# Routing gates in two rounded four-byte parts, two tokens' one-hots at a time

### What does this kernel compute?

```python
def peer_ffn(xn, w_query, sub_keys, expert_down, expert_up):
    ...
    idx = jnp.take_along_axis(cand_i, best_pos, axis=-1)   # 16 heads x 16 picks of 128 * 128 experts
    gates = jax.nn.softmax(best_s, axis=-1)
    ...
    def block(args):
        xb, ib, gb = args
        u = expert_down[ib]
        act = jax.nn.gelu(jnp.einsum('tkd,td->tk', u, xb).astype(f32))
        vv = expert_up[ib]
        return jnp.einsum('tk,tkd->td', (gb * act).astype(vv.dtype), vv)
```

### What was edited?

The gate is split into two parts instead of three, both held in the four-byte rounded type that the main products use, and so are the one-hots. A group is two tokens instead of four, and there are two groups per block: one behind the first half of the block's products, one behind the second. The number of blocks that carry gates stays at 64; the products per token go from three to two, all of 128 columns.

```diff
 
         i_t, j_t = (place(n, [P, T], 1024 * k) for k, n in enumerate(("i_t", "j_t")))
 
-        gate_t = place("gate_t", [P, T, 3], 2048, BF16)
-        HOTS = 4
-        hot_i = place("hot_i", [P, HOTS, P], 3584, BF16)
-        hot_j = place("hot_j", [P, HOTS, 3, P], 3584 + 256 * HOTS, BF16)
-        assert 3584 + 1024 * HOTS <= X_AT
+        gate_t = place("gate_t", [P, T, 2], 2048, F32R)
+        HOTS = 2
+        hot_i = place("hot_i", [P, HOTS, P], 4096, F32R)
+        hot_j = place("hot_j", [P, HOTS, 2, P], 4096 + 512 * HOTS, F32R)
+        assert 4096 + 1536 * HOTS <= X_AT
         RING_AT = X_AT + 32768
         W_AT = RING_AT + 40960
         assert base + W_AT + 131072 <= nc.sbuf_usable_end, (base, nc.sbuf_usable_end)
...
-        gate_rest = place("gate_rest", [P, T], R_AT + 10240)
...
 
         def gated_before(j):
 
-            return HOTS * min(max(j - GATE0, 0), GROUPS)
+            return min(2 * HOTS * max(j - GATE0, 0), T)
 
         hg_h = place("hg_h", [P, 4, T], X_AT, F32R)
         hg_l = place("hg_l", [P, 4, T], X_AT + 4096, F32R)
...
             V.tensor_copy(i_t[:], ps[:, 4, 0:T])
             V.tensor_copy(j_t[:], ps[:, 5, 0:T])
             V.tensor_copy(gate_t[:, :, 0], ps[:, 6, 0:T]).then_inc(gate_split, 1)
-            for part in range(2):
-
-                dve.wait_ge(gate_split, 2 * part + 1)
-                V.tensor_tensor(gate_rest[:], gate_rest[:] if part else ps[:, 6, 0:T],
-                                gate_t[:, :, part], ALU.subtract).then_inc(gate_split, 1)
-                dve.wait_ge(gate_split, 2 * part + 2)
-                V.tensor_copy(gate_t[:, :, part + 1], gate_rest[:])\
-                    .then_inc(gate_split if part == 0 else routed, 1)
+            dve.wait_ge(gate_split, 1)
+            V.tensor_tensor(gate_t[:, :, 1], ps[:, 6, 0:T], gate_t[:, :, 0].bitcast(F32),
+                            ALU.subtract).then_inc(routed, 1)
             dve.wait_ge(routed, 1)
 
             def one_hots(m):
...
                 for n in range(HOTS):
                     t = HOTS * m + n
                     ins = V.scalar_tensor_tensor(
-                        out=hot_j[:, n], in0=iota_ps.unsqueeze(1).to_broadcast([P, 3, P]),
+                        out=hot_j[:, n], in0=iota_ps.unsqueeze(1).to_broadcast([P, 2, P]),
                         scalar=j_t[:, t:t + 1],
-                        in1=gate_t[:, t, :].unsqueeze(2).to_broadcast([P, 3, P]),
+                        in1=gate_t[:, t, :].bitcast(F32).unsqueeze(2).to_broadcast([P, 2, P]),
                         op0=ALU.is_equal, op1=ALU.mult)
                 ins.then_inc(hot_done, 1)
 
...
             def gate_tokens(m):
 
                 dve.wait_ge(gmat_done, m + 1)
-                j = GATE0 + m + 1
+                j = GATE0 + m // 2 + 1
                 dve.wait_ge(free_a, 67 + j)
-                gates = ps[:, 4 + m % 2, :].rearrange("p (t j) -> p t j", j=P)
+                gates = ps[:, 4 + m % 2, 0:HOTS * P].rearrange("p (t j) -> p t j", j=P)
                 v = gm[:, 0:j, tokens_of(m)].rearrange("p j t -> p t j")
                 chain.inc(V.tensor_tensor(v, gates[:, :, 0:j], v, ALU.mult))
                 v = gm[:, j:NKEY, tokens_of(m)].rearrange("p j t -> p t j")
...
 
 
             one_hots(0)
-            for m in range(GROUPS):
-                block_sums(GATE0 + m)
-                if m + 1 < GROUPS:
-                    one_hots(m + 1)
-                if m:
-                    gate_block(GATE0 + m)
-                gate_tokens(m)
-            for j in range(GATE0 + GROUPS, NKEY):
+            one_hots(1)
+            for b in range(GROUPS // 2):
+                block_sums(GATE0 + b)
+                if 2 * b + 2 < GROUPS:
+                    one_hots(2 * b + 2)
+                if b:
+                    gate_block(GATE0 + b)
+                gate_tokens(2 * b)
+                if 2 * b + 3 < GROUPS:
+                    one_hots(2 * b + 3)
+                gate_tokens(2 * b + 1)
+            for j in range(GATE0 + GROUPS // 2, NKEY):
                 if j == NKEY - 1:
                     hidden_lo(0, 0)
                     hidden_lo(0, 1)
...
                          stop=False)
                 return M.matmul(t_bank(b_), w_l, xh[:, i_, :], start=False, stop=last)
 
-            def t_block(i, k0, bank, wide=True):
-
+            def t_block(i, k0, bank, wide=True, between=None):
 
                 for half in range(2):
                     k = k0 + half
+                    if half and between:
+                        between()
                     for j in range(8):
                         if j % 4 == 0:
                             ready(i, k, j // 4)
...
 
             r0 = ROUND0["peer_down"]
 
-            def down_blocks(i, after_block=None, wide=False, summed=False):
+            def down_blocks(i, gates_at=None, wide=False, summed=False):
                 for j in range(4):
                     if summed:
                         pe.wait_ge(down_summed, i * 4 + (j - 3 - GATE0))
                     else:
                         pe.wait_ge(free_a, i * 4 + (67 + j - 3))
-                    t_block(i * 2 + (r0 + j // 2), 2 * (j % 2), j, wide=wide)
-                    if after_block:
-                        after_block(i, j)
+                    t_block(i * 2 + (r0 + j // 2), 2 * (j % 2), j, wide,
+                            (lambda j=j: gates_at(i, j, 0)) if gates_at else None)
+                    if gates_at:
+                        gates_at(i, j, 1)
 
             for j in range(4):
                 t_block(r0 + j // 2, 2 * (j % 2), j, wide=False)
...
             with pe.Fori(8, GATE0 // 4) as i:
                 down_blocks(i)
 
-            def gates_of(i, j):
-
-                m = i * 4 + (j - GATE0)
+            def gates_of(i, j, half):
+
+                m = i * 8 + (2 * (j - GATE0) + half)
                 pe.wait_ge(hot_done, m + 1)
                 if not isinstance(m, int) or m >= 2:
 
                     pe.wait_ge(gated_done, m - 1)
                 for n in range(HOTS):
-                    for part in range(3):
-                        ins = plain(ps[:, 4 + j % 2, n * P:(n + 1) * P], hot_i[:, n, :],
-                                    hot_j[:, n, part, :], part == 0, part == 2)
+                    for part in range(2):
+                        ins = plain(ps[:, 4 + half, n * P:(n + 1) * P], hot_i[:, n, :],
+                                    hot_j[:, n, part, :], part == 0, part == 1)
                 ins.then_inc(gmat_done, 1)
 
             pe.wait_ge(routed, 1)
             g0 = GATE0 // 4
             down_blocks(g0, gates_of, True)
-            with pe.Fori(g0 + 1, g0 + GROUPS // 4) as i:
+            with pe.Fori(g0 + 1, g0 + GROUPS // 8) as i:
                 down_blocks(i, gates_of, True, True)
-            with pe.Fori(g0 + GROUPS // 4, 32) as i:
+            with pe.Fori(g0 + GROUPS // 8, 32) as i:
                 down_blocks(i, None, True, True)
 
             def up_piece(i, k, half, first=False, last=False):
...
```

### What did one profiled run look like?

How to read it: one execution, slowest core, us unless ns; L and a number is a source line. 1 busy time by engine, 2 the same in 40 slices (tenths; PEclk the granted TensorE clock), 3 DMA queues, 4 the chain that set the end, 5 groups by cost and what they waited for, 6 DMA issues and landing times.

```text
span 3259.4 us, 53398 instructions
## 1 busy us (share of the span) xinstructions
PE 3193.3 (98%) x17508; PEld 2740.3 (84%) x17508; DVE 1290.1 (40%) x2294; ACT 1497.5 (46%) x2060; POOL 2873.8 (88%) x2172
## 2 busy tenths in 40 slices
PE   8989899999999999999999999999999999999999
PEld 7768788888888877788878999988888888888887
DVE  5477144444300023656622370477783211122111
ACT  5734454444444455534443345333333555555554
POOL 7887889999899977987788888888888999999998
PEclk9999999999999999999999999999999999999999
DMA  6444555555566654554455555555555655556555
GB/s 227 168 142 140 184 174 187 190 189 188 192 203 193 196 171 143 182 172 156 145 185 196 175 177 186 172 166 167 167 167 180 213 192 189 192 193 193 193 193 180
DMA packets 160781, 588.32 MB, mean 180 GB/s; under 512 B 18064, under 2 KB 18320, under 8 KB 159664
## 3 DMA queue, kind: packets, MB, share of 16 engines
q1 hardware_dynamic: 158336, 572.59, 53.8%
q10 hardware_dynamic: 2352, 14.45, 1.3%
HBM read 582.78 MB, written 4.19 MB: 180 GB/s over the span
## 4 chain that ended last, share of the span: by engine, by line
PE 63%; issue 1%; DVE 1%; ACT 0%; POOL 0%; ACTq 0%; DVEq 0%; POOLq 0%
PE ps L1877 14%; PE ps L1879 14%; PE ps L1878 14%; PE ps L1886 11%; PE ps L1888 6%; PE ps L1968 3%; POOL lo L482 0%; PE ps L1963 0%; PE ps L2243 0%; PE ps L2025 0%; DVE hx L1360 0%; DVE xx L1047 0%; ACT hi L509 0%; DVE hx_end L1853 0%; ACT g L844 0%
## 5 line engine op out<-in xcount | busy, mean ns | idle before, releaser
L482 POOL TENSOR_TENSOR lo<-raw,hi 128x512 fp32r<-128x512 f32 x2168 | 2873.6, 1341 | 375.9 <-ACT hi L509 134.1
L509 ACT ACTIVATE hi<-raw 128x1024 fp32r<-128x1024 f32 x1084 | 1131.3, 1059 | 927.6 <-DMA raw<-in_stream 427.3
L1886 PE MATMUL ps<-xx,hi 128*128 128x512 f32 x3520 | 1246.3, 397 | 12.7 <-POOL lo L482 8.9
L1888 PE MATMUL ps<-xx,lo 128*128 128x256 f32 x3520 | 986.9, 280 | 0.0
L1886 PEld LDWEIGHTS ps<-xx,hi 128*128 128x128 f32 x3520 | 662.0, 188 | 163.5 <-POOL lo L482 6.8
L1888 PEld LDWEIGHTS ps<-xx,lo 128*128 128x128 f32 x3520 | 668.0, 190 | 0.2
L1877 PE MATMUL ps<-hi,hg_h 128*128 128x512 f32 x1024 | 399.6, 390 | 0.0
L1879 PE MATMUL ps<-hi,hg_l 128*128 128x512 f32 x1024 | 399.5, 390 | 0.0
L1878 PE MATMUL ps<-lo,hg_h 128*128 128x512 f32 x1024 | 399.2, 390 | 0.0
L1877 PE MATMUL ps<-hi,xx 128*128 128x512 f32 x608 | 245.6, 404 | 13.2 <-POOL lo L482 12.8
L1879 PE MATMUL ps<-hi,xx 128*128 128x512 f32 x608 | 238.8, 393 | 0.0
(11 more groups left out here) (324 smaller groups left out, 3618.4 us busy)
## 6 DMA issues: line engine op xcount, KB each, us to landing
raw<-in_stream SPq DMA_DIRECT2D x1084, 512.0 KB, 3.3
gbc<-in_gains ACTq DMA_DIRECT2D x3, 1024.0 KB, 4.9
hx<-in_x SPq DMA_DIRECT2D x4, 512.0 KB, 8.4
wg<-in_w_gates ACTq DMA_DIRECT2D x1, 2048.0 KB, 8.7
bias<-in_rpb ACTq DMA_DIRECT2D x1, 2048.0 KB, 8.2
spill<-hx ACTq DMA_DIRECT2D x1, 2048.0 KB, 12.2
hx_end<-spill ACTq DMA_DIRECT2D x1, 2048.0 KB, 9.5
out<-hx_end SPq DMA_DIRECT2D x8, 256.0 KB, 3.6
```

What stands on the lines that cost most here:

```text
L482: nc.gpsimd.tensor_tensor(lo[:, k % 2, n], raw[:, k, n], hi[:, k, n].bitcast(F32), ALU.subtract)\
L509: nc.scalar.activation(hi[:, k, :], raw[:, k, :], ACT.Copy).then_inc(hi_done, 1)
L1886: M.matmul(ps[:, b_, :], w_h, xx[:, i_].rearrange("p a t -> p (a t)"), start=first, stop=False)
L1888: return M.matmul(t_bank(b_), w_l, xh[:, i_, :], start=False, stop=last)
```

### What were the times without the change?

| | before |
|---|---|
| time, median of three runs | 3276.98 us (3270.74 to 3279.72) |
| the profiled execution | 3261.31 us, span 3259.4 us |
| TensorE products busy | 3193.3 us, 98% of the span |
| TensorE weight loads busy (they overlap the products) | 2740.3 us, 84% |
| GpSimd busy | 2873.8 us, 88% |
| ScalarE busy | 1497.5 us, 46% |
| VectorE busy | 1290.1 us, 40% |
| granted TensorE clock, mean | 0.994 |
| stretch of the gates, 2067 to 2465 us | TensorE busy 398.00 us, VectorE 309.05 us, GpSimd 326.29 us, granted clock 1.00 |

### What was expected?

TensorE was taken as the bound: eight load-paced gate products add 0.25 to 0.3 us a block, 16 to 19 us over 64 blocks, and VectorE's tie may add a few us; 3297 us predicted, range 3282 to 3353.

### Faster or slower?

New time over old: 1.0049, so close to no change.

The changed kernel takes 3287.51 us (median of 7 runs, 3282.24 to 3288.55) against 3273.26 us before (7 runs, 3263.38 to 3279.72). The ratio is 1.0049, 95% interval 1.0035 to 1.0064: slower by half a per cent, 11 to 21 us.

The account below looks back on a forecast made before the run.

Parts of the forecast that it names:

- TensorE sets the time in this stretch: Gates' stretch: TensorE busy throughout, VectorE idle about 1.2 us of each 6.2 us block, so TensorE's price for gates decides.
- Loads, not streaming, set the pace of the new products: Gate products: four-byte loads of 128 columns take about 108 ns, twice their streaming, so products go at 110 to 120 ns.
- The size of that term: Eight gate products a block: 0.9 to 0.95 us, 0.25 to 0.3 us more than before, 16 to 19 us over 64 blocks.
- the sum: Gates over 64 blocks: 16 to 19 us for load-paced products, plus possibly a few us for VectorE; 3297 us predicted.
- VectorE may cost a few us, being in a tie: Between two gate groups, VectorE's sums, one-hots, block product and token work just fill TensorE's about 3.2 us; may cost a few us.
- The quarter-pace case: Narrow four-byte gate products take about 240 ns each, 1.9 us a block, some 75 us in all, 3352 us; chance about a quarter.
- the case of full pace: Gate products: loads hide behind streaming, 54 ns kept, VectorE keeps up; 14 us less, 3263 us; chance of any faster result 0.10.
- the worse case: Gate products at the unrounded products' pace, about 240 ns from 64 records in 7.6 us for 32 products; chance about a quarter.

### Why was the prediction right, and which of its terms were off?

The main cause of the measured loss is the load of the four-byte one-hot tile. Each gate product loads 128 columns of it; loads follow each other at 0.112 us, and a product that streams only 128 columns, 54 ns in the two-byte form, cannot cover that. Eight such products took 0.80 us a block where twelve two-byte ones had taken 0.66. Three runs show it. With the same eight products in two-byte types, the rest behind the second part left out, the kernel fell from 0.49% above the kernel before to 0.23% below it. With the four-byte products unchanged but for a load of 64 columns instead of 128, it was 0.21% below. With both parts of a token in one product of 256 columns, so with half the loads (and the sum of the parts left out), it was 0.19% below. All three kept the two visits per block.

Point by point:

- *TensorE sets the time in this stretch.* Right: it stayed busy for all of it, 413.30 us of 413.30 between the first and the last gate product, while VectorE worked 286 us. That VectorE's work got shorter gained nothing.

- *Loads, not streaming, set the pace of the new products.* Right, and it decided the sign. The slope read from loads of 32 and 128 four-byte columns, 108 and 189 ns, also foretold the load of 64 columns, which took 134. The Trainium skill, page "TensorE: Matmul & The Clock Gate", section "Weight-path perf modes — Fast Weight Load (FWL) and DoubleRow", says that the faster load is on for 128 weights of a type that is not FP32. The traces fit that, 98 ns for a two-byte load and 191 for a four-byte one, if the rounded four-byte type counts as FP32, which the page does not say. The same page of the Trainium skill, section "LDWEIGHTS (loading the stationary operand)", gives columns divided by 1.2 as the ns of a load; worked out for 128 columns that is an estimate of 107. The four-byte loads here came 112 ns apart.

- *The size of that term: 0.25 to 0.3 us a block, 16 to 19 us in all.* Too large. The four products of a visit took 0.39 to 0.40 us, not 0.44 to 0.48, since the first load goes on under the main product ahead of it: the second gate product starts 0.06 us after the first, and only the others come 0.11 us apart. The products cost 0.14 us a block more than before, 8.9 us over 64 blocks.

- *What the sum left out: the second visit.* The first main pair after the gates takes longer than others, and a block now has two of these: 0.110 us instead of 0.085, 1.6 us in all. (The last two-byte product hands 0.03 us on to that pair; counted with the gates, the pairs cost 3.4 us more and the products 7.1.) The other main pairs of the stretch ran at 0.351 us instead of 0.347, another 2.9 us. That these belong to the second visit is not shown: in the changed kernel's trace the main pairs ran at 0.353 us from 500 to 850 us too, where there are no gates and both kernels do the same. With the three two-byte parts kept and only the visits split, the kernel was 0.39% slower than before; by its trace 4.1 of 11.2 us were VectorE's, which came late in a quarter of the visits, and 2.4 the slower pairs. So the second visit is a cause, but a smaller one than the load. The products that were too dear in the sum and the restarts that were missing from it partly cancelled: 13.4 us by the trace against 20 us predicted (3297 against 3277 us), and 14 us between the medians. That the total came as near as this is partly luck.

- *VectorE may cost a few us, being in a tie.* It cost nothing in the changed kernel: no gate product started late. The tie was real, though. VectorE has to work a visit's gate matrices into `gm` before their PSUM bank is free for the next visit but one, and in the tightest visit it had done so 0.19 us ahead of the first gate product. With one-hots for three parts, 0.13 us longer a token, this came late, and it also did so where the gate products got cheaper: with one product per token TensorE lost 3.5 us by it.

- *The quarter-pace case and the case of full pace.* Neither came. Four-byte products of 128 columns went at 0.10 us, neither 0.24 nor 0.054; with a load of half the columns they went at 0.06, so the streaming is at most a little slower than that of the two-byte ones. The row from which the worse case took its 240 ns held the true pace. The unrounded products of the key scores are 32 in the kernel and 64 in the trace, each record with a load of its own, so a product is two such records:

```profile
1778.87 1.42 PEld L1968 LDWEIGHTS ps<-keys_t,qry_t 128*128 128x128 f32 x12
1780.21 0.19 PEld L1877 LDWEIGHTS ps<-xx,hi 128*128 128x128 f32 x1
```

Twelve such loads take 1.34 us in the kernel before, 0.112 us each, and that is the pace at which the loads of the changed kernel came.

The three moves in the change, by the blocks of the traces: two visits +11.2 us in the old form (4.1 of them VectorE's lateness, which all but goes with the third part), the third part dropped -15.7 us (from three to two two-byte parts), the four-byte form +17.9 us (from two two-byte parts to two four-byte ones). The gain from fewer products was there, and the type gave it back.

### What carries over to other kernels?

In these runs a product took the longer of its load and its streaming, so count both before a type is changed: a four-byte tile of 128 columns took 0.11 us to load here, which a product of 256 columns (0.117 us) covers and one of 128 does not. Read the pace from the starts of records that load and stream the same shape; the record of a single load, 0.19 us, is longer than the distance between two. Where two products share the loaded tile, one wider product saves a load; if their results were to be added, that sum then falls to another engine, and the run with one wide product left it out. A break in a run of main products had a price at its end behind narrow products, so split such work into more visits only for something that pays for it.

### What did the runs show of the hardware that was not expected?

The first main pair after a break is longer by 0.085 us after two-byte products, by 0.055 after four-byte products of 128 columns (0.051 with 64 loaded), and not at all after four-byte products of 256 columns. With the 0.03 us that the last two-byte product hands on taken off, the break costs 0.05 to 0.06 us behind every kind of product of 128 columns. That fits a main load of 0.11 us of which a product of 128 columns covers only half, but no run tests it apart.

Main pairs have two paces at the same granted clock, 1.00 (2.4 GHz). From 500 to 850 us, where there are no gates and the kernels run the same products, TensorE executed in the kernel before and in the changed kernel (us, busy us, products, clock, DMA share, GB/s):

```profile
500.00:850.00 350.00, 350.00 (x2021) 1.00 0.58 189
500.00:850.00 350.00, 350.00 (x1983) 1.00 0.57 185
```

That is 0.3467 us a pair against 0.3533, with every third pair at 0.36 us. The slower pace there is in the traces of the changed kernel and of the kernel with two two-byte parts, and in none of the other four; two of those have it behind the gates, from 2500 us on. Between 435 and 974 us it put the changed kernel 8.8 us behind the kernel before, with no part of the change at work. So a difference of a few us between two single traces need not come from the change, and spans are best compared over the stretch that was changed. What sets the pace stays open: in the gates' stretch of the changed kernel the mean pair is 0.351 to 0.352 us whichever instruction of VectorE, ScalarE or GpSimd runs beside it.
